# The expert block of a one-core transformer layer: fp32 matmuls replaced by three fp32r terms on split weight chunks

**Profiler page.** The page is one execution under the profiler, slowest core; times in us unless marked ns, Lnnn a source line. Parts: engine busy times, 40 slices in busy tenths (PEclk is TensorE's granted clock), DMA queues, the critical chain, the costliest instruction groups (busy, mean ns, idle before and its releaser), DMA issues. The chain is left out here.

```text
span 2818.4 us, 26601 instructions
## 1 busy us (share of the span) xinstructions
PE 2176.1 (77%) x9656; PEld 1497.7 (53%) x9657; DVE 1095.2 (39%) x1725; ACT 616.0 (22%) x1106; POOL 326.3 (12%) x388
## 2 busy tenths in 40 slices
PE   4988796787873266866899999978734899898990
PEld 1877575676443156753388888844422444444440
DVE  1446465787344774743133454432240000000005
ACT  4332233565113211120122111101100111111110
POOL 0000221000001333330001222200010000000002
PEclk8999798899885577778999999988866999999995
DMA  6220562110101522111332333220116445677717
GB/s 225 70 34 20 145 211 46 41 37 15 38 8 46 119 61 52 25 44 47 116 86 85 84 88 92 72 98 23 67 71 229 151 154 175 237 295 266 258 68 309
DMA packets 220951, 303.46 MB, mean 108 GB/s; under 512 B 71196, under 2 KB 139692, under 8 KB 218796
## 3 DMA queue, kind: packets, MB, share of 16 engines
q1 hardware_dynamic: 188240, 233.89, 25.6%
q0 software_dynamic: 15136, 45.76, 5.8%
q10 hardware_dynamic: 17472, 22.42, 2.3%
HBM read 233.78 MB, written 61.47 MB: 105 GB/s over the span
## 5 line engine op out<-in xcount | busy, mean ns | idle before, releaser
L1607 PE MATMUL ps<-me_h_high,me_w_high 128*128 128x512 f32 x512 | 199.5, 390 | 0.0
L1608 PE MATMUL ps<-h_low,me_w_high 128*128 128x512 f32 x512 | 199.4, 390 | 0.0
L1609 PE MATMUL ps<-me_h_high,me_w_low 128*128 128x512 f32 x512 | 199.2, 389 | 0.0
L2121 PE MATMUL ps<-ex_Wd,ex_hT 128*128 x384 | 170.5, 597 | 18.3 <-ACT ex_hT L2158 18.3
L2103 PE MATMUL ps<-ex_Wg,ex_xT 128*128 x384 | 182.5, 631 | 0.0
L2103 PE MATMUL ps<-ex_Wu,ex_xT 128*128 x384 | 168.7, 592 | 0.0
L2187 DVE TENSOR_TENSOR ex_hh<-ex_gs,ps 128x512 f32<-128x512 f32 x24 | 16.5, 689 | 327.4 <-PE ps L2103 327.4
L1791 PE MATMUL ps<-ou_wo,yT 128*128 128x512 f32 x256 | 125.7, 655 | 6.2 <-DMA ou_wr<-w_router 6.2
L2103 PEld LDWEIGHTS ps<-ex_Wg,ex_xT 128*128 128x128 f32 x384 | 77.6, 205 | 94.8 <-issue 94.8
L2121 PEld LDWEIGHTS ps<-ex_Wd,ex_hT 128*128 128x128 f32 x384 | 71.0, 190 | 103.7 <-issue 103.7
L2103 PEld LDWEIGHTS ps<-ex_Wu,ex_xT 128*128 128x128 f32 x384 | 73.0, 190 | 91.8 <-issue 91.8
(11 more groups left out here) (409 smaller groups left out, 4017.6 us busy)
## 6 DMA issues: line engine op xcount, KB each, us to landing
ex_Wg<-moe_w_gate SPq DMA_DIRECT2D x16, 2048.0 KB, 10.8
ex_Wu<-moe_w_up SPq DMA_DIRECT2D x16, 2048.0 KB, 11.7
ex_Wd<-moe_w_down SPq DMA_DIRECT2D x16, 2048.0 KB, 9.9
xs<-region SPq DMA_DIRECT2D x16, 1024.0 KB, 10.2
me_w_raw<-w_in SPq DMA_DIRECT2D x32, 512.0 KB, 4.8
ex_xt<-xs SPq DMA_DIRECT2D x24, 512.0 KB, 10.6
ys<-ex_yo ACTq DMA_DIRECT2D x24, 512.0 KB, 6.6
region<-w_mod POOLq DMA_DIRECT2D x43, 256.0 KB, 3.3
```

The source lines that it names most:

```text
L1607: pe.matmul(g.ps[:, s + j, :], wh, h_high[:, k, cols], start=(k == 0), stop=False)
L1608: pe.matmul(g.ps[:, s + j, :], wh, h_low[:, k, cols], start=False, stop=False)
L1609: i = pe.matmul(g.ps[:, s + j, :], wl, h_high[:, k, cols], start=False, stop=(k == KD - 1))
L2121: i = pe.matmul(g.ps[:, DOWN[s][m], :], hT[s][:, k, :], part(Wd, slot[s], k * D + 512 * m), start=(k == 0), stop=(k == FF // P - 1))
```

**Starting point.**

| what | value |
|---|---|
| time, median of 3 runs | 2820.05 us (2818.17 to 2820.28) |
| the profiled execution's own time, and its span | 2820.17 us, 2818.4 us |
| TensorE matmul busy over the whole span | 2176.1 us (77%) |
| VectorE busy, ScalarE busy over the whole span | 1095.2 us (39%), 616.0 us (22%) |
| mean granted clock of TensorE over the span | 0.866 |
| matmuls of the experts, busy (gate, up, down) | 182.5, 168.7, 170.5 us (384 records each, 592 ns) |
| matmuls of the experts, first and last start | 2154.0 us (gate), 2752.4 us (down) |
| VectorE, one 128x512 operation with a PSUM operand in the experts | 0.69 us |
| ScalarE, one 128x512 copy from PSUM in the experts | 0.60 us |
| 50 us of the experts (2500 to 2550): TensorE, VectorE, ScalarE, GpSimd busy | 45.45, 4.14, 7.24, 0.00 us |
| the same 50 us: granted clock, share of the DMA engines, rate | 0.97, 0.77, 288 GB/s |
| 10 us inside a burst of loads (2570 to 2580): rate | 391 GB/s |
| 50 us of the merge (1600 to 1650): TensorE busy, granted clock | 50.00 us, 1.00 |

**Reference program.**

```python
D_MODEL, D_FF, N_EXPERTS, TOP_K, MOE_BLOCK = 1024, 512, 16, 2, 128

def moe_ffn(h, w_router, router_bias, w_g, w_u, w_d):
    ...
    xs = h_pad[row_token].reshape(n_blocks, MOE_BLOCK, D)

    def expert_block(args):
        xb, e = args
        return (jax.nn.silu(xb @ w_g[e]) * (xb @ w_u[e])) @ w_d[e]

    y = lax.map(expert_block, (xs, block_expert)).reshape(P, D) * row_weight[:, None]
    return jnp.zeros((N + 1, D), h.dtype).at[row_token].add(y)[:N]
```

**Change tried.** Each 2 MB weight piece is cut into four chunks of 128x1024. A pair has 24 chunks: gate and up of block 0, gate and up of block 1, down of block 0 and of block 1. For every chunk ScalarE copies the high part as fp32r (`high`) and VectorE subtracts it from the raw chunk for the low part (`low`), into a ring of four chunks; TensorE then does six fp32r matmuls on it (high x high, high x low, low x high, for two 128x512 tiles). The turned rows and the turned h are split in the same way. `w_used`, counted by TensorE after every chunk, frees ring places and loaded pieces. Silu is now a Sigmoid on ScalarE and two products on VectorE. The zero tile and the row blocks move to space that another tensor held.

```diff
-    two = lambda n, s: [sb(f"{n}{j}", s) for j in range(2)]
-    Wg, Wu, Wd = sb("Wg", [P, 2, KD * FF]), sb("Wu", [P, 2, KD * FF]), sb("Wd", [P, 2, FF * D // P])
-    xt, xT = two("xt", [P, D]), two("xT", [P, KD, P])
-    gs, hh, hT = two("gs", [P, FF]), two("hh", [P, FF]), two("hT", [P, FF // P, P])
+    two = lambda n, s, d=F32: [sb(f"{n}{j}", s, d) for j in range(2)]
+    RING = 4
+    CHUNKS = 12
+    CH = D
+    raw = [sb(n, [P, 2, KD * FF]) for n in ("Wg", "Wu", "Wd")]
+    w_high, w_low = sb("w_high", [P, RING, CH], F32R), sb("w_low", [P, RING, CH], F32R)
+    xt = [nc.alloc_sbuf_tensor_at(f"ex_xt{j}", [P, D], F32, offset=g.modb_at + 4 * D * j).ap() for j in range(2)]
+    zt = nc.alloc_sbuf_tensor_at("ex_zt", [P, D], F32, offset=g.modb_at + 8 * D).ap()
+    x_high, x_low = two("x_high", [P, KD, P], F32R), two("x_low", [P, KD, P], F32R)
+    hh = two("hh", [P, FF])
+    h_high, h_low = two("h_high", [P, FF // P, P], F32R), two("h_low", [P, FF // P, P], F32R)
     yo = two("yo", [P, D])
-    zt = sb("zt", [P, D])
...
+    TURNED = ((0, 1), (6, 7))
     DOWN = ((0, 1), (7, 6))
+
+
+    CHUNK = [(s, w, c) for s, w in ((0, 0), (0, 1), (1, 0), (1, 1), (0, 2), (1, 2)) for c in range(4)]
+    PAIR = len(CHUNK)
...
+    def used(eng, q, j):
+        eng.wait_ge(e.w_used, PAIR * j + PAIR + q + 1)
+
+    def raw_chunk(q, slot):
+        s, w, c = CHUNK[q]
+        return raw[w][:, bass.ds(slot[s], 1), c * CH:(c + 1) * CH].rearrange("p o f -> p (o f)")
...
-                        for W, v, loaded, free, n_ in ((Wg, wgv, e.g_loaded, e.g_free, FF), (Wu, wuv, e.u_loaded, e.u_free, FF), (Wd, wdv, e.d_loaded, e.d_free, D)):
-                            sp.wait_ge(free[s], j + 1)
+                        for W, v, loaded, free, n_ in ((raw[0], wgv, e.g_loaded, 8 * s + 4, FF), (raw[1], wuv, e.u_loaded, 8 * s + 8, FF), (raw[2], wdv, e.d_loaded, 4 * s + 20, D)):
+                            sp.wait_ge(e.w_used, PAIR * j + free)
                             sp.wait_ge(loaded, sets)
...
         for s in range(2):
-            for f in (e.x_free, e.g_free, e.u_free, e.d_free):
-                pe.sem_inc(f[s], 1)
-        part = lambda W, w, at: W[:, bass.ds(w, 1), at:at + 512].rearrange("p o f -> p (o f)")
+            pe.sem_inc(e.x_free[s], 1)
+        pe.sem_inc(e.w_used, PAIR)
         with pe.Fori(0, N2) as j:
             with pe.If(j < n):
-                sets = [entry(pe, SETS16, 2 * j + s, 16, 16 * NEXP) for s in range(2)]
-                slot = [entry(pe, SLOT, 2 * j + s, 0, 1) for s in range(2)]
                 for s in range(2):
                     pe.wait_ge(e.x_loaded[s], 16 * j + 16)
-                    if s == 0:
-                        pe.wait_ge(e.y_act[0], j + 1)
-                        pe.wait_ge(e.y_dve[0], j + 1)
-                    else:
-                        pe.wait_ge(e.xT_act[0], j + 1)
-                        pe.wait_ge(e.xT_dve[0], j + 1)
+                    pe.wait_ge(e.y_act[s], j + 1)
+                    pe.wait_ge(e.y_dve[s], j + 1)
                     for k in range(KD):
-                        i = pe.transpose(g.ps[:, k // 4, (k % 4) * P:(k % 4 + 1) * P], xt[s][:, k * P:(k + 1) * P], g.ident[:, :])
+                        i = pe.transpose(g.ps[:, TURNED[s][k // 4], (k % 4) * P:(k % 4 + 1) * P], xt[s][:, k * P:(k + 1) * P], g.ident[:, :])
                     i.then_inc(e.x_free[s], 1)
 
-                def gate_up(s):
-                    pe.wait_ge(e.xT_act[s], j + 1)
-                    pe.wait_ge(e.xT_dve[s], j + 1)
-                    for w, W, loaded, free in ((0, Wg, e.g_loaded, e.g_free), (1, Wu, e.u_loaded, e.u_free)):
-                        pe.wait_ge(loaded, sets[s] + 16)
-                        for k in range(KD):
-                            i = pe.matmul(g.ps[:, 2 + 2 * s + w, :], xT[s][:, k, :], part(W, slot[s], k * FF), start=(k == 0), stop=(k == KD - 1))
-                        i.then_inc(free[s], 1)
+                def chunk_ready(q):
+                    pe.wait_ge(e.w_low_done, PAIR * j + q + 1)
+
+                def into(q):
+                    s, w, c = CHUNK[q]
+                    chunk_ready(q)
+                    out = g.ps[:, 2 + 2 * s + w, :]
+                    for m in range(2):
+                        k = 2 * c + m
+                        wh, wl = w_high[:, q % RING, 512 * m:512 * m + 512], w_low[:, q % RING, 512 * m:512 * m + 512]
+                        pe.matmul(out, x_high[s][:, k, :], wh, start=(k == 0), stop=False)
+                        pe.matmul(out, x_high[s][:, k, :], wl, start=False, stop=False)
+                        i = pe.matmul(out, x_low[s][:, k, :], wh, start=False, stop=(k == KD - 1))
+                    i.then_inc(e.w_used, 1)
 
                 def turn_h(s):
                     pe.wait_ge(e.h_done[s], j + 1)
-                    if s == 0:
-                        pe.wait_ge(e.y_dve[1], j + 1)
                     for k in range(FF // P):
                         i = pe.transpose(g.ps[:, 6, k * P:(k + 1) * P], hh[s][:, k * P:(k + 1) * P], g.ident[:, :])
                     i.then_inc(e.h_turned[s], 1)
 
-                def down(s):
-                    pe.wait_ge(e.hT_kept[s], j + 1)
-                    pe.wait_ge(e.d_loaded, sets[s] + 16)
+                def down(q):
+                    s, w, k = CHUNK[q]
+                    chunk_ready(q)
+                    for m in range(2):
+                        out = g.ps[:, DOWN[s][m], :]
+                        wh, wl = w_high[:, q % RING, 512 * m:512 * m + 512], w_low[:, q % RING, 512 * m:512 * m + 512]
+                        pe.matmul(out, h_high[s][:, k, :], wh, start=(k == 0), stop=False)
+                        pe.matmul(out, h_high[s][:, k, :], wl, start=False, stop=False)
+                        i = pe.matmul(out, h_low[s][:, k, :], wh, start=False, stop=(k == FF // P - 1))
+                    i.then_inc(e.w_used, 1)
+
+                for s in range(2):
+                    pe.wait_ge(e.x_split[s], j + 1)
+                    for q in range(8 * s, 8 * s + 4):
+                        into(q)
                     if s == 1:
-                        pe.wait_ge(e.y_act[1], j + 1)
-                    for m in range(2):
-                        for k in range(FF // P):
-                            i = pe.matmul(g.ps[:, DOWN[s][m], :], hT[s][:, k, :], part(Wd, slot[s], k * D + 512 * m), start=(k == 0), stop=(k == FF // P - 1))
-                    i.then_inc(e.d_free[s], 1)
-
-                gate_up(0)
-                gate_up(1)
-                turn_h(0)
-                down(0)
+                        turn_h(0)
+                    for q in range(8 * s + 4, 8 * s + 8):
+                        into(q)
+                pe.wait_ge(e.h_split[0], j + 1)
+                down(16)
+                down(17)
                 turn_h(1)
-                down(1)
+                down(18)
+                down(19)
+                pe.wait_ge(e.h_split[1], j + 1)
+                for q in range(20, 24):
+                    down(q)
...
+                sets = [entry(act, SETS16, 2 * j + s, 16, 16 * NEXP) for s in range(2)]
+                slot = [entry(act, SLOT, 2 * j + s, 0, 1) for s in range(2)]
+
+                def high(q):
+                    s, w, c = CHUNK[q]
+                    if c == 0:
+                        act.wait_ge((e.g_loaded, e.u_loaded, e.d_loaded)[w], sets[s] + 16)
+                    act.wait_ge(e.w_used, PAIR * j + PAIR + q + 1 - RING)
+                    act.activation(w_high[:, q % RING, :], raw_chunk(q, slot), ACT.Copy).then_inc(e.w_high_done, 1)
+
+                def x_copy(s):
                     act.wait_ge(e.x_free[s], j + 2)
-                    act.activation(xT[s][:, 4:8, :].rearrange("p k i -> p (k i)"), g.ps[:, 1, :], ACT.Copy).then_inc(e.xT_act[s], 1)
-
-                def silu(s):
-                    act.wait_ge(e.g_free[s], j + 2)
-                    act.activation(gs[s][:, :], g.ps[:, 2 + 2 * s, :], ACT.Silu).then_inc(e.silu_done[s], 1)
-
-                def finish(s):
-                    act.wait_ge(e.d_free[s], j + 2)
+                    for m in range(2):
+                        act.activation(x_high[s][:, 4 * m:4 * m + 4, :].rearrange("p k i -> p (k i)"), g.ps[:, TURNED[s][m], :], ACT.Copy).then_inc(e.x_high_done[s], 1)
+
+                def gate(s):
+                    used(act, 8 * s + 3, j)
+                    act.activation(hh[s][:, :], g.ps[:, 2 + 2 * s, :], ACT.Sigmoid).then_inc(e.gate_done[s], 1)
+
+                def h_copy(s):
+                    act.wait_ge(e.h_turned[s], j + 1)
+                    act.activation(flat(h_high[s]), g.ps[:, 6, :], ACT.Copy).then_inc(e.h_high_done[s], 1)
+
+                def y_copy(s):
+                    used(act, 4 * s + 19, j)
                     act.wait_ge(e.y_free[s], 16 * j + 16)
                     act.activation(yo[s][:, 0:512], g.ps[:, DOWN[s][0], :], ACT.Copy).then_inc(e.y_act[s], 1)
+
+                def y_store(s):
```

(103 more changed lines are left out.)

**Outcome.** Change in run time: -1.8%.

| what | before | changed |
|---|---|---|
| time, median of 4 runs | 2820.16 us (2818.17 to 2825.01) | 2770.88 us (2767.22 to 2771.74) |
| ratio, 95% interval | | 0.982 (0.9803 to 0.9837) |
| span of the profiled execution | 2818.4 us | 2768.2 us |
| last scatter before the experts, start of the issue | 2119.6 us | 2125.1 us |
| experts, first gate matmul to last down matmul | 2154.0 to 2752.4: 598.4 us | 2159.5 to 2702.8: 543.3 us |

The kernel became 49 us faster, 1.8%. All of it lies in the experts (55.1 us less).

A forecast was written before the change was run, and what follows sets the result against it. TensorE was taken to bound the experts, with VectorE becoming as tight: 41.5 us a pair plus 0.1 us a chunk gives 43.5 us. Twelve times (49.9 minus 43.5) is 77 us less, so 2743 us, between 2708 and 2785.

The forecast's parts named there:

- The unit price of an fp32r matmul, taken from the merge: In the experts: 144 fp32r matmuls a pair at the merge's 0.227 us each take 32.7 us, 8.5 us less.
- VectorE becomes as tight as TensorE: In a pair: VectorE's new work, 37.5 us, makes it as tight as TensorE (32.7 us plus 2.8 us of transposes).
- About 0.1 us more per chunk for waits and dynamic addresses: In the experts: an estimated 0.1 us a chunk on top of 41.5 us a pair, giving 43.5 us.
- A restart of 4.7 us with TensorE idle between pairs: At a pair's end: VectorE's order serialises last output copy, first high and low part, rows split; TensorE idle about 4.7 us.
- The second row block lands about when the restart needs it: At the change of pairs: the second row block, asked for at chunk 19, lands about as late as the restart needs it.
- In the kernel before, 3.2 us of a pair wait for the second row block: In the experts before the change: of a pair's 50.7 us, 3.2 us were read as waiting for the second row block.
- The rival, a subtraction of 3.42 us as in the merge: In the experts: 24 subtractions at 3.42 us make a pair some 90 us, about 3300 us total; slower got 0.06.
- the stated 41.5 us: In the experts: the time worked out for a pair before the estimated addition for waits and dynamic addresses, about 41.5 us.

**Why the prediction was right in direction and range, and where its sum went wrong.**

The main cause of the gain is the cheaper matmul work. Three fp32r matmuls start 0.68 us apart in all where one fp32 matmul took 0.86 us, each with 512 columns, so a pair's matmuls fell from 41.2 to 32.7 us, 102 us over twelve pairs. The kernel gained 49 us (2820.16 to 2770.88 us). More than half of those 102 us, 58 us, was given back at the changes of pairs: TensorE starts its weight matmuls later after each of them, and the first ones run at half pace.

The balance of the experts, first to last weight matmul (598.4 to 543.3 us, 55.1 less), summed over all pairs of the two traces. The gap is the time from the first transpose of a pair's rows to its first weight matmul.

| term | us |
|---|---|
| matmuls, 12 x (32.7 - 41.2) | -102 |
| TensorE's gap at a change of pairs, 5.1 us before, 9.4 us after on average, 11 times | +47 |
| matmuls at half pace at the start of a pair: 13.8 us lost in all before, 24.5 us after | +11 |
| TensorE's waits for the turned h, 18.3 us in all before, 8.0 us after | -10 |
| sum | -54 |

The 6 us between 55 and 49 come from ahead of the experts: in the changed profile they began 5.5 us later.

Point by point:

- **The unit price of an fp32r matmul, taken from the merge (0.227 us): right.** Chunks of six start 1.36 us apart.
- **VectorE becomes as tight as TensorE: right.** With one of the three terms taken from TensorE, 131 us of matmuls, the kernel gained only 50 us and VectorE ran without a pause. With half of VectorE's subtractions taken away the chunks stayed 1.36 us apart, so in the changed kernel TensorE still sets the pace inside a pair.
- **About 0.1 us more per chunk for waits and dynamic addresses, 2 us a pair: wrong, it was zero.** Six matmuls of 0.227 us are the whole 1.36 us.
- **A restart of 4.7 us with TensorE idle between pairs: the step that failed.** TensorE was idle for 6.9 us of the gap on average (6.5 us at the change at 2471 us), and the gap with the transposes of the rows was 9.4 us. The chain was the forecast one (last output copy, high part, low part, split rows), but it left out that ScalarE now begins each pair with four register loads from memory. As ScalarE's program waits for TensorE's last result before its store, these loads cannot start sooner, and everything behind them waits. With the four loads alone moved into the pair before, ScalarE's idle time fell from 4.97 to 1.67 us, the gap to 6.3 us on average with TensorE idle for 3.8 us of it, and the kernel to 2730.8 us. That is 3.3 us for four loads at the head of a pair, 0.83 us each with the arithmetic around them. The load instruction alone took between 0.27 and 1.18 us at the heads of the pairs and 0.27 to 0.29 us in the middle of them. The Trainium skill, page "DMA: Bandwidth & Descriptors", section "Latency and other measured facts", gives a floor of about 600 ns for a `tensor_load`. The records of this instruction in this case's traces go down to 0.27 us, below that floor, and the measurement decides.
- **Nothing was set down for the clock: a second missing term.** In the gap the granted clock went from 1.00 to 0.50, and the twelve matmuls behind it took 4.8 us on average (5.21 us at the change at 2471 us) instead of 2.72. With idle matmuls in the gap the granted clock stayed at 1.00, the gap was about as long (9.3 us on average), and the kernel took 2753.7 us, 17 us less. The kernel before had the same fall behind its shorter gap, for 1.1 us on average. The Trainium skill, page "TensorE: Matmul & The Clock Gate", section "What's actually happening", says that the half clock is the resting state and that activity lifts it; the run with idle matmuls agrees.
- **The second row block lands about when the restart needs it: near enough.** At the change at 2471 us it is turned 3.6 us after TensorE could have turned it, yet before the split of chunk 0 is done. With its load moved ahead of the weights the gap stayed at 9.3 us on average; the kernel gained 11 us, and the trace puts 8.9 us of it at the start of the first pair. Nor does it limit once ScalarE's loads are out of the way: with both moved the gap was 6.2 us, with the register loads alone 6.3 us.
- **In the kernel before, 3.2 us of a pair wait for the second row block: misread.** TensorE's transposes waited 3.01 us for ScalarE's copy of the rows turned before, which stood behind a table load of 1.28 us. The lines below show the wait where both row blocks had been asked for more than 40 us earlier; it was the same 3.01 us, and 3.0 to 3.1 us at all eleven changes. The sum did not use this reading.
- **The rival, a subtraction of 3.42 us as in the merge: did not occur.** All 288 took 1.22 us, with GpSimd idle.

```profile
2201.12 4.49 SPq L2062 DMA_DIRECT2D ex_xt<-xs  x2
...
2251.06 1.28 ACT L2142 ACT_TABLE_LOAD   x1 [1.25 <-issue]
2252.35 0.60 ACT L2142 ACTIVATE ex_xT<-ps 128x512 f32<-128x512 f32 x1
2253.05 1.75 PE L2094 MATMUL ps<-ident,ex_xt 128*128 128x128 f32 x8 [3.01 <-ACT ex_xT L2142]
```

So the forecast gain of 77 us came down to 49 us. From the start of one pair to the start of the next it was 50.3 us before and 46.1 us after, where 43.5 us had been forecast. Of these 2.6 us too many, TensorE's idle time in the gap is 2.2 us (6.9 instead of 4.7) and the half clock 2.1 us (instead of nothing). Everything else, the transposes, the turns of h and the waits, came to 4.5 us instead of 6.1 us, and so was 1.6 us better. Two loose ends of the sum itself moved it towards the measured time: the named terms (32.7, 2.8 and 4.7 us) make 40.2 us, and the 1.3 us up to the stated 41.5 us are given no source; and 49.9 us is a twelfth of a stretch with only eleven changes in it, so that by its own terms the forecast for the experts was 517 us, 81 us less and not 77. The range, 2708 to 2785 us, held the measured time, in part because the room for waits that did not come covered some of the restart and the clock.

What stays open: why the four register loads take longer at the head of a pair than in its middle, and how the place of the transposes in the gap sets the number of matmuls at half pace. With the loads of registers and of rows both moved ahead, the 8.7 us won at the start of the first pair were given back in that half pace (8.4 us more at the eleven changes and 1.3 us more in the first pair, against 0.8 us less gap).

**What to carry to other kernels.**

Where work moves from one engine to a pipeline of three, price the places where the pipeline drains: write the restart out instruction by instruction for each engine, with the register loads, branches and table loads at the head of the loop body, for they begin only after that engine's last wait. Values that the next iteration needs can be loaded before that wait and carried in registers. After such a gap look at the granted clock as well, and count the first matmuls at the price of the level that the rows show.

**What the runs showed of the hardware that was not expected.**

- Four loads of values into ScalarE's registers cost 3.3 us of its program at the head of a pair, 0.83 us each (idle time 4.97 against 1.67 us with them moved). The same four in the middle of a pair took 2.5 us with their arithmetic, 0.28 us each for the load instruction alone against up to 1.18 us at the head.
- An fp32r matmul of 512 columns starts 0.227 us after the one before at a granted clock of 1.00 and 0.427 us at 0.50, the two levels 2.4 and 1.2 GHz.
- When TensorE did 1.76 us of transposes in the middle of its gap, five matmuls ran at half pace afterwards; with the same work at the gap's beginning seven did, for the same gap of 6.2 us. Over all changes the first twelve matmuls took 4.2 us with the rows mostly turned late and 4.9 us with all of them turned at once.
